# Two seams ahead of the MLPs taken block by block, with the weight parts after the first squares

## The chip, the cores and the metric

The kernel runs on one core of a Trainium2 chip. The metric is the device time of one execution in microseconds (us), less is better. A core has TensorE (PE, matrix products), VectorE (DVE), ScalarE (ACT), GpSimd (POOL) and SyncE (SP, which issues most of the DMAs here). Each engine works through its own list of instructions in order; they wait for each other by semaphores.

## What is computed

Two models in a row on 256 tokens of width 1024, in float32: a first one of two layers (a state space mixer and an attention with chosen keys, each followed by an MLP), and a second one with one layer. The change touches the two places where a mixer ends and the MLP begins:

```python
def rms_norm(x, g):
    y = xf * lax.rsqrt(jnp.mean(xf * xf, axis=-1, keepdims=True) + NORM_EPS)
    return (y * g.astype(jnp.float32)).astype(x.dtype)

def sq_relu_mlp(h, w1, w2):
    a = jax.nn.relu(h @ w1)
    return (a * a) @ w2

    for i in range(DEPTH):                      # DEPTH = 2, D_FF = 4096
        pre = rms_norm(h, norm_g[i, 0])
        mix = s5_mixer(pre, ...) if i % 2 == 0 else dsa_mixer(pre, att_w_in[j], att_w_out[j])
        h = h + rms_norm(mix, norm_g[i, 1])
        ff = sq_relu_mlp(rms_norm(h, norm_g[i, 2]), mlp_w1[i], mlp_w2[i])
        h = h + rms_norm(ff, norm_g[i, 3])
```

## The kernel before

**Products in parts.** Each float32 number is split into a high part that PE's fast float32 format (fp32r) holds and the rest: `HI` and `LO` for weights, `XH` and `XL` (the two planes of the tile X2, "X" in the rows) for the normed input, `HH` and `HL` for the hidden values. A product is three matmuls, high x high, high x low and low x high.

**Weights.** They come in pieces of 1 MB, two parts a and b of 512 KB each, into the two slots of `raw`. ACT copies each part into `HI` (L1426, `hi_next`, `hi_to(n)` up to piece n), DVE makes the low part of a and POOL that of b (L464, `low_part`; DVE by `lo_next`, `lo_to`; POOL by `upto`). `HI` and `LO` hold four pieces; a slot is free for ACT when PE has counted the piece that was there as done (`piece_done`). SP asks for the piece after next when the low parts of a slot of `raw` are done. Pieces 3 and 4 belong to the mixer's last product of layer 0, pieces 5 and 6 are the first two of the first MLP; P_ATT + 9 to P_ATT + 12 are the attention's last product, P_ATT + 13 and P_ATT + 14 the first two of the second MLP.

**A seam.** When the sum `acc` (two blocks of 128 tokens by 1024) is complete, these steps follow for each block tb: ACT squares the halves of acc and adds them up (L1442, `squares`, `post_block`), POOL makes `rstd` of that (L508 nv and L509, `row_rstd`), DVE multiplies acc by the gain into `y` (L2010, `scaled`) and adds y times rstd to `h` (L2017, `residual`). Then the next norm: ACT squares of h (L1442, `pre_block`), POOL rstd, DVE y from h (L1988, `pre_block`). PE turns y by eight transposes per block (L717, `norm_transpose`, in four quarters of 4 transposes), ACT copies them to XH (L1471, `xT_high`), DVE makes XL (L2002, `xT_low`), and PE goes on. While PE waits it runs fillers on zeros (L678, `keep_busy`), 20 in front of the first quarter ahead of an MLP.

**Two forms of seam.** Most norms are in the tuple `BY_BLOCK` or not. In the form by block (DVE's and ACT's `by_block`, used behind both MLPs) the first block goes through the whole chain and PE begins on it while the second is still on its way. Ahead of both MLPs the plain form is used: `post` for both blocks, then `pre` for both, then all four quarters. There ACT and DVE make the parts of the next two pieces (`hi_to(6)`, `lo_to(6)`, or P_ATT + 14) ahead of the seam, and POOL ahead of its rstd, by `upto`.

**The MLP.** Sixteen chunks of 256 hidden units. The up product of a chunk is `ch_wide`: for two columns groups j and eight k one matmul of HI with both planes of X2 (512 columns, L651) and one of LO with XH (256 columns, L653). The down product (`down`, L699) adds to acc, which `clear_acc` (L682) sets to zero. The first chunk's up product is alone, then they alternate.

**Numbers of the seams.** "First seam" is ahead of the first MLP (the span's 100 to 120 us), "template" is the existing seam by block between the first MLP and the attention (288 to 307 us), "third seam" is ahead of the second MLP (431 to 452 us).

## Time and profile before

| | us |
|---|---|
| median of 3 runs (lowest, highest) | 1326.11 (1323.52, 1328.61) |
| the profiled execution | 1326.4 |
| its span in the profile | 1324.4 |
| PE busy | 1263.8 |
| DVE busy | 987.9 |
| ACT busy | 682.8 |
| POOL busy | 426.0 |

The span is the time from the first to the last instruction in the trace; what the device counts around it is 2.0 us. Busy time of PE contains fillers on zeros.

### The profile page before, as it was taken

The page shows a single profiled execution, that of the slowest core. Times are in us where ns is not written, and L with a number is a line of the kernel's source. Part 1 is how long each engine was busy: PE and PEld are TensorE (multiplying, and loading weights), DVE is VectorE, ACT ScalarE, POOL GpSimd, SP SyncE. Part 2 cuts the span into 40 slices and gives each one's busy share as a digit, 9 for nine tenths or more (in the row PEclk, how much of TensorE's full clock was granted, in tenths as well). Part 3 has the DMA queues.
Part 4 walks back from the last instruction along what each step waited for, and adds up shares of the span by engine and source line. Part 5 has one row for each costly group of instructions (what it writes and reads, how often), then busy time and mean ns, then how long its engine had stood idle before and what let it go on. Part 6 is the DMA issues. An engine that isn't in the chain of part 4 may idle for free.

```text
span 1324.4 us, 20666 instructions
## 1 busy us (share of the span) xinstructions
PE 1263.8 (95%) x7609; PEld 1080.6 (82%) x7609; DVE 987.9 (75%) x1429; ACT 682.8 (52%) x1157; POOL 426.0 (32%) x223
## 2 busy tenths in 40 slices
PE   6999999998889999999999999999999999999998
PEld 5876888876667688887778888798999967899997
DVE  7886777776875677777586754478888875799997
ACT  5765444444455544444464544255556633555553
POOL 5014444443202444444354311220000013355543
PEclk9999999999989999999999999999999999999999
DMA  7035655545113466654456533255545424366663
GB/s 216 29 124 179 191 190 190 190 136 191 64 64 97 158 191 190 190 190 132 145 190 191 166 91 95 80 144 160 154 132 169 148 80 127 98 191 190 190 190 111
DMA packets 166363, 197.03 MB, mean 149 GB/s; under 512 B 9982, under 2 KB 131326, under 8 KB 166270
## 3 DMA queue, kind: packets, MB, share of 16 engines
q1 hardware_dynamic: 164939, 191.48, 47.0%
q10 hardware_dynamic: 1362, 4.74, 1.1%
q8 instruction: 39, 0.64, 0.2%
q14 instruction: 23, 0.18, 0.0%
HBM read 195.14 MB, written 1.05 MB: 148 GB/s over the span
## 4 chain that ended last, share of the span: by engine, by line
PE 80%; DVE 10%; ACT 4%; DMA 3%; issue 2%; POOL 1%; SPq 0%; DVEq 0%; ACTq 0%
PE acc L699 22%; PE wk L651 9%; PE wk L613 9%; PE wk L614 8%; PE wk L615 8%; PE wk L653 5%; PE wk L678 2%; PE wk L1181 1%; PE acc L613 1%; DVE LO L464 1%; PE acc L914 1%; PE acc L1207 1%; PE acc L615 1%; PE acc L614 1%; PE acc L678 1%
## 5 line engine op out<-in xcount | busy, mean ns | idle before, releaser
L464 POOL TENSOR_TENSOR LO<-raw,HI 128x1024 fp32r<-128x1024 f32 (+1 forms) x162 | 387.7, 2400 | 615.3 <-ACT HI L1426 538.8
L1426 ACT ACTIVATE HI<-raw 128x1024 fp32r<-128x1024 f32 (+3 forms) x382 | 365.8, 995 | 130.5 <-PE acc L699 37.4
L464 DVE TENSOR_TENSOR LO<-raw,HI 128x1024 fp32r<-128x1024 f32 (+1 forms) x160 | 261.9, 1640 | 96.7 <-ACT HI L1426 96.5
L613 PE MATMUL wk<-X,HI 128*128 128x256 f32 x784 | 225.1, 287 | 5.8 <-ACT arena L1854 3.2
L614 PE MATMUL wk<-X,HI 128*128 128x256 f32 x784 | 222.4, 284 | 0.0
L615 PE MATMUL wk<-X,LO 128*128 128x256 f32 x784 | 222.3, 284 | 0.0
L651 PE MATMUL wk<-X,HI 128*128 128x512 f32 x512 | 182.4, 399 | 2.5 <-DVE X L2002 2.5
L613 PEld LDWEIGHTS wk<-X,HI 128*128 128x128 f32 x784 | 150.7, 192 | 9.7 <-issue 5.3
L614 PEld LDWEIGHTS wk<-X,HI 128*128 128x128 f32 x784 | 150.9, 193 | 1.0
L615 PEld LDWEIGHTS wk<-X,LO 128*128 128x128 f32 x784 | 150.9, 192 | 0.0
L653 PE MATMUL wk<-X,LO 128*128 128x256 f32 x512 | 143.7, 281 | 0.0
L699 PE MATMUL acc<-HI,HH 128*128 128x512 f32 x392 | 122.5, 394 | 2.5 <-DVE HL L2584 1.8
L699 PE MATMUL acc<-LO,HH 128*128 128x512 f32 x392 | 121.2, 390 | 0.0
L699 PE MATMUL acc<-HI,HL 128*128 128x512 f32 x392 | 120.9, 390 | 0.0
L651 PEld LDWEIGHTS wk<-X,HI 128*128 128x128 f32 x512 | 96.2, 188 | 26.3 <-issue 2.9
L653 PEld LDWEIGHTS wk<-X,LO 128*128 128x128 f32 x512 | 96.7, 189 | 1.1
L613 PE MATMUL wk<-HI,X 128*128 128x512 f32 x208 | 84.2, 405 | 4.2 <-DVE X L2002 4.2
L699 PEld LDWEIGHTS acc<-LO,HH 128*128 128x128 f32 x392 | 73.6, 188 | 16.0
L699 PEld LDWEIGHTS acc<-HI,HL 128*128 128x128 f32 x392 | 73.6, 188 | 15.7
L2260 DVE TENSOR_TENSOR HL<-arena,HH 128x512 fp32r<-128x512 f32 x32 | 84.0, 2624 | 2.8 <-ACT HH L1619 2.8
L699 PEld LDWEIGHTS acc<-HI,HH 128*128 128x128 f32 x392 | 69.4, 188 | 17.0 <-DVE HL L2584 2.6
L614 PE MATMUL wk<-LO,X 128*128 128x512 f32 x208 | 82.6, 397 | 0.0
(394 smaller groups left out, 2127.5 us busy)
## 6 DMA issues: line engine op xcount, KB each, us to landing
raw<-in_mlp_w SPq DMA_DIRECT2D x128, 512.0 KB, 3.8
raw<-in_w_in SPq DMA_DIRECT2D x100, 512.0 KB, 4.1
raw<-in_w_up SPq DMA_DIRECT2D x44, 512.0 KB, 4.0
raw<-in_w_down SPq DMA_DIRECT2D x44, 256.0 KB, 3.3
raw<-in_att_w_in SPq DMA_DIRECT2D x16, 512.0 KB, 4.2
raw<-in_w_ssd_proj SPq DMA_DIRECT2D x16, 512.0 KB, 3.8
raw<-in_att_w_out SPq DMA_DIRECT2D x8, 512.0 KB, 3.6
raw<-in_w_out SPq DMA_DIRECT2D x8, 512.0 KB, 3.6
```

Source lines behind the costliest of these rows:

```text
L464: tensor_tensor(LO[:, s, cs], raw[:, s % 2, "ab".index(part), 0:m], HI[:, s, cs].bitcast(F32), ALU.subtract).then_inc(S(f"lo_{part}"), 1)
L613: mm(o, lh, rh, start=start, stop=False, skip_group_check=skip)
L614: mm(o, lh, rl, start=False, stop=False, skip_group_check=skip)
L615: return mm(o, ll, rh, start=False, stop=stop, skip_group_check=skip)
L651: mm(o, HI[:, s, w:w + P], X2[:, k, :, :].rearrange("p r t -> p (r t)"), start=k == 0, stop=False, skip_group_check=True)
L653: last = mm(o[:, 0:SEQ], LO[:, s, w:w + P], XH[:, k, :], start=False, stop=k == KD - 1, skip_group_check=True)
L678: mm(o, zero_bf[:, 0:P], zero_bf[:, :], start=True, stop=True, skip_group_check=True)
L699: last = mm(acc[:, tb, n * 512:(n + 1) * 512], lhs[:, ts], w[:, s, c:c + 512], start=begin, stop=end, skip_group_check=True)
L914: last = mm(acc[:, tb, n * 512:(n + 1) * 512], lhs[:, par, kk, ts], w[:, slots[par], c:c + 512], start=False, stop=end, skip_group_check=True)
L1181: last = mm(wkf[:, o:o + K], qT2[hs, gi * 4 + hd // 2, tb * P:(tb + 1) * P], kT2[hs, gi * 4 + hd // 2, 0:K], start=True, stop=True)
L1426: A(HI[:, s, j * m:(j + 1) * m], raw[:, s % 2, j, 0:m], ACT.Copy).then_inc(S(f"hi_{part}"), 1)
L2260: TT(HL[:, par, :, :], sq_b[:, par, :].rearrange("p (j t) -> p j t", j=2), HH[:, par, :, :].bitcast(F32), ALU.subtract).then_inc(S("hid_lo ...
```

## The change

It makes both plain seams seams by block. On ACT and DVE `by_block` gets the number of the last piece whose parts are to be made inside it: ACT makes the HI parts behind the squares of acc's first block, DVE its LO parts behind the first `scaled`; there DVE also does the second residual ahead of the first low part of X. POOL's `row_rstd` takes both norms of a seam, block by block. PE takes the first up chunk in two halves of 128 tokens by a new function `ch_block`, with 10 fillers ahead of the first and 3 ahead of the second half, and takes the attention's last two pieces block by block. DVE's parameters of the second model (`block2_params`) go from the first seam to behind the first hidden chunk of the first MLP.

```diff
-        BY_BLOCK = (3, 4, 7, 8)
+        BY_BLOCK = range(1, 9)
...
             upto(6)
-            row_rstd(1)
-            row_rstd(2)
+            row_rstd(1, 2)
...
+            def ch_block(s, bank, tb, norm):
+
+                ts = slice(tb * P, (tb + 1) * P)
+                for j in range(2):
+                    o = wk[:, bank + j, :].rearrange("p (r t) -> p r t", r=2)
+                    for k in range(KD):
+                        w = k * 256 + j * P
+                        if j == 0:
+                            xT_wait(norm, tb, k)
+                        mm(o[:, :, ts], HI[:, s, w:w + P], X2[:, k, :, ts], start=k == 0, stop=False, skip_group_check=True)
+                        last = mm(o[:, 0, ts], LO[:, s, w:w + P], XH[:, k, ts], start=False, stop=k == KD - 1,
+                                  skip_group_check=True)
+                return last
...
-                norm_transpose(1 + 2 * layer, 20, 2)
-                base = layer * MC
+                base, n = layer * MC, 1 + 2 * layer
+                norm_transpose(n, 10, 0, (0, 1))
+                s = arrived()
+                for tb in range(TB):
+                    if tb == 1:
+                        norm_transpose(n, 3, 0, (2, 3))
+                    last = ch_block(s, 0, tb, n)
+                used(last)
+                clear_acc()
...
-            for p in range(2, 4):
-                s = arrived()
-                used(down(s, lambda kk: (XH[:, 2 * p + kk, :], XL[:, 2 * p + kk, :]), p == 3))
+            last_slots = [arrived(), arrived()]
+            for tb in range(TB):
+                for p in range(2, 4):
+                    last = out_half(last_slots[p - 2], p, tb)
+                    if tb == 1:
+                        used(last)
+                if tb == 0:
+                    last.then_inc(S("acc_first"), 1)
...
-            def by_block(j, n, last_piece, nt):
+            def by_block(j, n, last_piece, nt, pieces=0):
 
                 post_block(n, last_piece, 0)
+                hi_to(pieces)
                 pre_block(j, 0)
                 post_block(n, last_piece, 1)
                 xT_high(nt, (0, 1))
...
-            hi_to(6)
-
-            post(1, 4)
+            by_block(0, 1, 4, 1, 6)
...
-            hi_to(P_ATT + 14)
-            post(3, P_ATT + 12)
+            by_block(2, 3, P_ATT + 12, 3, P_ATT + 14)
             mlp(1, P_ATT + 13)
...
-            def by_block(j, e, n):
+            def by_block(j, e, n, pieces=0):
 
                 scaled(j, e, 0)
+                lo_to(pieces)
                 residual(e, 0)
                 pre_block(n, e + 1, 0)
                 scaled(j, e, 1)
-                xT_low(n, (0, 1))
-                residual(e, 1)
+                if pieces:
+                    residual(e, 1)
+                    xT_low(n, (0, 1))
+                else:
+                    xT_low(n, (0, 1))
+                    residual(e, 1)
...
-            lo_to(6)
-            post(0, 1)
+            by_block(0, 1, 1, 6)
+
+            def block2_params():
...
                 hidden_low(0, 0)
+                if layer == 0:
+                    block2_params()
```

How the order moves. A row is line, operation, what is written and read, and the semaphores that it waits for; `acc_first` counts first blocks of acc that are complete, `loaded` DMAs, `hi` and `lo` parts. Lines are those of each kernel.

ACT in the third seam, before:

```order
212 L1426 ACTIVATE HI<-raw 128x1024 [waits loaded_a0,piece_done]
213 L1426 ACTIVATE HI<-raw 128x1024 [waits loaded_b0]
214 L1426 ACTIVATE HI<-raw 128x1024 [waits loaded_a1,piece_done]
215 L1426 ACTIVATE HI<-raw 128x1024 [waits loaded_b1]
216 L1442 ACTIVATE arena,ssq<-acc 128x512 [waits ssq_ready,acc_first] x2
217 L1442 ACTIVATE arena,ssq<-acc 128x512 [waits ssq_ready,piece_done] x2
218 L1442 ACTIVATE arena,ssq<-h 128x512 [waits ssq_ready,h_ready] x4
219 L1471 ACTIVATE X<-wk 128x4x128 [waits xT_psum] x4
```

The same place in the change:

```order
214 L1463 ACTIVATE arena,ssq<-acc 128x512 [waits ssq_ready,acc_first] x2
215 L1447 ACTIVATE HI<-raw 128x1024 [waits loaded_a0,piece_done]
216 L1447 ACTIVATE HI<-raw 128x1024 [waits loaded_b0]
217 L1447 ACTIVATE HI<-raw 128x1024 [waits loaded_a1,piece_done]
218 L1447 ACTIVATE HI<-raw 128x1024 [waits loaded_b1]
219 L1463 ACTIVATE arena,ssq<-h 128x512 [waits ssq_ready,h_ready] x2
220 L1463 ACTIVATE arena,ssq<-acc 128x512 [waits ssq_ready,piece_done] x2
221 L1487 ACTIVATE X<-wk 128x4x128 [waits xT_psum] x2
222 L1463 ACTIVATE arena,ssq<-h 128x512 [waits ssq_ready,h_ready] x2
223 L1487 ACTIVATE X<-wk 128x4x128 [waits xT_psum] x2
```

The four copies moved from ahead of the wait for acc's first block to behind its squares. The first seam has the same move.

POOL in the third seam, the same in both kernels (the x3 are the attention's last piece and the two pieces of the MLP):

```order
63 L464 TENSOR_TENSOR LO<-raw,HI 128x1024 [waits hi_b] x3
64 L508 TENSOR_SCALAR nv<-ssq 128x1 [waits ssq_ready]
65 L509 TENSOR_TENSOR rstd<-nv,half 128x1 [waits pool_step]
66 L508 TENSOR_SCALAR nv<-ssq 128x1 [waits ssq_ready]
67 L509 TENSOR_TENSOR rstd<-nv,half 128x1 [waits pool_step]
```

Nothing moved here but what the second pair is for: the second block of acc before, the first block of h in the change.

DVE in the first seam, in the change (before, the LO part in row 145, and the parameters, stand ahead of row 143, and both blocks' residuals ahead of the first product y<-h):

```order
141 L464 TENSOR_TENSOR LO<-raw,HI 128x1024 [waits hi_a]
142 L2230 TENSOR_TENSOR headall<-cst 128x32 [waits consts_in]
143 L2022 TENSOR_TENSOR y<-acc,gpost 128x512 [waits ssq_ready,gpost_in]
144 L2022 TENSOR_TENSOR y<-acc,gpost 128x512 [waits ssq_ready]
145 L464 TENSOR_TENSOR LO<-raw,HI 128x1024 [waits hi_a,dve_step]
146 L2029 SCALAR_TENSOR_TENSOR h<-y,rstd,h 128x512 [waits rstd_ready]
147 L2029 SCALAR_TENSOR_TENSOR h<-y,rstd,h 128x512
148 L2000 SCALAR_TENSOR_TENSOR y<-h,rstd,gpre 128x512 [waits rstd_ready,gpre_in]
```

DVE's low part of the second piece moved between the scaling of the first block and its residual.

## Rows read from the trace of the kernel before

**Rows 1.** Page, part 1: busy time of an engine, share, instructions

```profile
PE 1263.8 (95%) x7609; PEld 1080.6 (82%) x7609; DVE 987.9 (75%) x1429; ACT 682.8 (52%) x1157; POOL 426.0 (32%) x223
```

**Rows 2.** Chain of waits in the first seam: start, us, what

```profile
110.66 1.42 DVE y L1988 x2
```

**Rows 3.** Timeline, first seam: start, us, engine, line, operation, [idle before <- releaser]

```profile
100.68 0.60 ACT L1442 ACTIVATE arena<-acc 128x512 f32<-128x512 f32 x1
...
100.79 2.40 POOL L464 TENSOR_TENSOR LO<-raw,HI 128x1024 fp32r<-128x1024 f32 x1 [2.89 <-ACT HI L1426]
...
103.20 4.49 PE L678 MATMUL wk<-zero_bf 128*128 128x512 bf16 x20
...
104.35 1.42 DVE L2017 SCALAR_TENSOR_TENSOR h<-y,rstd,h 128x512 f32<-128x512 f32 x2 [1.59 <-POOL rstd L509]
...
113.75 3.91 ACT L1426 ACTIVATE HI<-raw 128x1024 fp32r<-128x1024 f32 x4 [0.33 <-issue]
...
114.01 0.47 PE L651 MATMUL wk<-X,HI 128*128 128x512 f32 x1 [1.23 <-DVE X L2002]
...
115.84 5.82 POOL L464 TENSOR_TENSOR LO<-raw,HI 128x1024 fp32r<-128x1024 f32 x2 [5.28 <-ACT HI L1426]
...
119.74 1.04 PE L682 MATMUL acc<-zero_bf 128*128 128x512 bf16 x4
```

**Rows 4.** Timeline, the template seam by block

```profile
288.47 0.60 ACT L1442 ACTIVATE arena<-acc 128x512 f32<-128x512 f32 x1 [1.98 <-PE acc L914]
...
290.89 1.41 DVE L2017 SCALAR_TENSOR_TENSOR h<-y,rstd,h 128x512 f32<-128x512 f32 x2 [0.34 <-POOL rstd L509]
...
294.21 1.41 DVE L1988 SCALAR_TENSOR_TENSOR y<-h,rstd,gpre 128x512 f32<-128x512 f32 x2 [1.91 <-POOL rstd L509]
...
295.54 1.28 DVE L2010 TENSOR_TENSOR y<-acc,gpost 128x512 f32<-128x512 f32 x2
...
298.08 1.29 DVE L2002 TENSOR_TENSOR X<-wk,X 128x512 fp32r<-128x512 f32 x2 [1.26 <-ACT X L1471]
298.92 0.47 PE L613 MATMUL wk<-HI,X 128*128 128x512 f32 x1 [1.14 <-DVE X L2002]
...
304.49 1.04 PE L717 MATMUL wk<-cst,y 128*128 128x128 f32 x8
...
306.50 0.50 PE L613 MATMUL wk<-HI,X 128*128 128x512 f32 x1 [0.98 <-DVE X L2002]
```

**Rows 5.** Timeline, third seam, ACT and PE

```profile
422.69 2.01 ACT L1426 ACTIVATE HI<-raw 128x1024 fp32r<-128x1024 f32 x2 [2.57 <-PE acc L1069]
...
425.21 0.61 PE L699 MATMUL acc<-HI,X 128*128 128x512 f32 x2
...
433.57 0.60 ACT L1442 ACTIVATE arena<-acc 128x512 f32<-128x512 f32 x1 [6.15 <-PE acc L699]
...
436.09 4.49 PE L678 MATMUL wk<-zero_bf 128*128 128x512 bf16 x20
...
445.94 0.47 PE L651 MATMUL wk<-X,HI 128*128 128x512 f32 x1 [1.23 <-DVE X L2002]
...
451.57 1.04 PE L682 MATMUL acc<-zero_bf 128*128 128x512 bf16 x4
```

**Rows 6.** Chain of waits in the first MLP: time that PE takes for each matmul

```profile
121.13 0.23 PE wk L651
121.36 0.12 PE wk L653
```

**Rows 7.** Timeline of PE, then the windows view: length, busy PE, PEld, DVE, ACT, POOL, clock, DMA

```profile
324.94 0.54 PE L937 MATMUL acc<-cst,arena 128*128 128x128 f32 x2 [3.35 <-ACT arena L1648]
...
325.00:328.60 3.60, 3.60 (x10) 2.90 (x11) 0.00 (x0) 0.67 (x2) 1.78 (x1) 0.53 0.91 290
```

**Rows 8.** Timeline of DVE, then chain of waits, first MLP chunk

```profile
122.91 0.69 DVE L2260 TENSOR_TENSOR HL<-arena,HH 128x512 fp32r<-128x512 f32 x1 [0.70 <-ACT HH L1619]
...
126.33 5.48 PE acc L699 x24
```

More of the change, by code:

```diff
@@ L558, in _ @@
             upto(P_ATT + 14)
-            row_rstd(5)
-            row_rstd(6)
+            row_rstd(5, 6)
             upto(P_ATT + 16)
@@ L641, in back_turned, with ch_wide @@
                 return last
-            def ch_wide(s, bank, norm=None):
+            def ch_block(s, bank, tb, norm):
[10 more added lines that the diff above has]
+                return last
+            def ch_wide(s, bank):
                 for j in range(2):
@@ L648, in ch_wide @@
                         w = k * 256 + j * P
-                        if norm is not None and j == 0:
-                            xT_wait(norm, 1, k)
                         mm(o, HI[:, s, w:w + P], X2[:, k, :, :].rearrange("p r t -> p (r t)"), start=k == 0, stop=False,
@@ L881, in mlp_up @@
                     s = arrived()
-                    used(ch_wide(s, 2 * par, norm=1 + 2 * layer if isinstance(c, int) and c == 0 else None))
+                    used(ch_wide(s, 2 * par))
                 def mlp_down(c, par, end=False):
@@ L1065, in out_half @@
                     q = 2 * p + kk
-                    for lhs, w, begin in ((OH, HI, kk == 0 and p == 0), (OH, LO, False), (OL, HI, False)):
+                    hi, lo = (OH, OL) if p < 2 else (XH, XL)
+                    for lhs, w, begin, end in ((hi, HI, q == 0, False), (hi, LO, False, False), (lo, HI, False, q == KD - 1)):
                         for n in range(2):
@@ L1069, in out_half @@
                             last = mm(acc[:, tb, n * 512:(n + 1) * 512], lhs[:, q, ts], w[:, s, c:c + 512],
-                                      start=begin, stop=False, skip_group_check=True)
+                                      start=begin, stop=end, skip_group_check=True)
                 return last
@@ L1450, in post_block @@
                     squares(acc, tb, n, sem, count)
-            def post(n, last_piece):
-                for tb in range(TB):
-                    post_block(n, last_piece, tb)
             def pre_block(j, tb):
@@ L2018, in residual @@
                         .then_inc(S("h_ready"), 1)
-            def post(j, e):
-                for tb in range(TB):
-                    scaled(j, e, tb)
-                    residual(e, tb)
-            def by_block(j, e, n):
+            def by_block(j, e, n, pieces=0):
                 scaled(j, e, 0)
+                lo_to(pieces)
                 residual(e, 0)
@@ L2229, in _ @@
-            TS(gpall[:, :, G_WB:G_WB + 4], cw[:, :, 16:24].rearrange("p k g -> p g k"), 0.5, None, ALU.mult)
-            TS(gpall[:, :, G_WC:G_WC + 4], cw[:, :, 24:32].rearrange("p k g -> p g k"), 0.5, None, ALU.mult)
-            TS(gpall[:, :, G_BB], cols[:, 2, R_CB + 16:R_CB + 24], 0.5, None, ALU.mult)
-            TS(gpall[:, :, G_BC], cols[:, 2, R_CB + 24:R_CB + 32], 0.5, None, ALU.mult)
-            for j, f in enumerate((0.5, 1.0)):
-                for k in range(3):
-                    blk, at = (3, k * 44) if k < 2 else (4, 0)
-                    TS(fpall[:, :, 4 * j + k], cols[:, blk, at + FC * j:at + FC * (j + 1)], f, None, ALU.mult)
-                last = TS(fpall[:, :, 4 * j + 3], cols[:, 2, R_FB + FC * j:R_FB + FC * (j + 1)], f, None, ALU.mult)
@@ L2242, in mlp @@
             def mlp(layer, first):
-                pre(1 + 2 * layer, 2 + 4 * layer)
-                xT_low(1 + 2 * layer)
                 base = layer * MC
```

32 lines of the change are left out of this document (18 added, 14 removed).

## The prediction

> **What bounds the kernel now.** The page comes first: PE is busy for 95% of the span [rows 1], so time is lost or gained only where PE stands still. In the MLPs themselves PE runs matmul behind matmul; what is left are the seams, the stretches where a sum is normalised, added to h, normalised again and turned for the next product. The chain of waits shows for the seam ahead of the first MLP that the end goes through DVE and POOL there and not through PE [rows 2]. Then the timelines. In the first seam the last matmul of the product ahead ends when the filler begins, 103.20, and the up product begins at 114.01 [rows 3]: 10.8 us of filler, transposes and standstill. In the third (ahead of the second MLP) it is 436.09 to 445.94, 9.9 us [rows 5]. These two are what the change rebuilds. Between them lies a seam that has its shape already, the one from the first MLP to the attention [rows 4]; it is my template for every step of the new ones.
>
> **The terms that don't change.** Names: S is the start of ScalarE's squares of acc's first token block, R the start of DVE's first residual, Q the start of DVE's first pre-norm product. With nothing in between the template has R = S + 2.42 (288.47 to 290.89) and Q = R + 3.32 (290.89 to 294.21) [rows 4].
>
> **The weight parts behind the first squares.** This is the largest term. Before, ScalarE's four HI copies of the first two up pieces were made while PE was still busy with the product ahead: at 422.69 in the third seam [rows 5], and ahead of S in the first. POOL's LO parts followed at once. In the changed order the copies stand behind the first two squares, and those wait for acc's first block. ScalarE is not the worst of it: POOL's order is the same as before, both LO parts first and then the four pairs of nv and rstd. So rstd of the first block, on which the first residual waits, now comes behind squares, two HI pairs and two LO parts, one after the other. The trace has this very group once, after the first seam: HI x4 from 113.75, POOL's two LO parts 115.84 + 5.82 = 121.66 [rows 3]. From the start of the copies to POOL's end are thus 7.91 us. From POOL's end to the residual are 1.16 (100.79 + 2.40 = 103.19 to 104.35) [rows 3]. Two squares of 0.60 with their reads take some 1.3. So R = S + 1.3 + 7.9 + 1.16 = S + 10.4, against 2.42 in the template: 8.0 us more on the path, in each of the two seams. It could be 1 us less each, if POOL's parts take 2.40 as at 100.79 and not 2.91. DVE's own LO parts and its wait for the first copy lie beside POOL's and cost nothing more.
>
> **By blocks.** First seam: S stays at 100.68, since the two pieces ahead are still taken one by one. Third seam: PE takes both last pieces for the first block and then for the second. Acc's first block was complete after 36 matmuls (425.21 to S at 433.57) and will be after 24: 24 x 0.227 = 5.45, so 430.66, and with the 0.2 that S was behind its matmuls, S = 430.85 [rows 5]. That gives 2.7 us.
>
> From Q on DVE goes: pre-norm (next start 1.33 later, 294.21 to 295.54), scaled block 1 (about 1.3), residual 1 (about 1.3), then the low part of X, after whose start PE begins 0.84 later (298.08 to 298.92) [rows 4]. So PE's first half chunk begins at Q + 4.8. In the template the low part goes ahead of the residual; here it waits 1.3 longer, and the second block comes as much earlier, which PE's work on the first hides.
>
> **The chunk in halves.** Before it is 16 pairs of 0.23 and 0.12 [rows 6], 114.01 to 119.74 = 5.7 us. After it is 32 pairs, of 256 and of 128 columns. The 256-column one is a 0.117 matmul as now. No fast row has a 128-column moving operand in fp32r with new weights, so I bound it: half of 0.117 is 0.058 if only columns count, 0.117 if the weight load counts (every 0.12 matmul here brings 128x128 new weights), 0.23 (the 512-column price) if short ones are punished. I take 0.117, because the shortest matmul in this stream is the nearest row, and the weights that it loads are the same. One half is then 16 x 0.234 = 3.7 us and both 7.5: 1.8 us more than before, with ends of -1.9 and +3.7 per seam around that.
>
> The Trainium skill, page "TensorE: Matmul & The Clock Gate", section "Back-to-back issue gap", gives about 81 ns for each matmul of 128 columns in a stream with weight loads; its section on LDWEIGHTS gives columns over 1.2 GHz, an estimate of 107 ns for 128. By the first the time would be 64 x 0.036 = 2.3 us under my forecast, by the second it stays within 0.7 of it; the change's saving in columns would thus not be a saving in time. No run here has shown it yet.
>
> **The clock.** After a standstill of 3.35 us the granted clock was 0.53 over the next 3.6 us, the lower level of 1.2 GHz [rows 7]. The new seams have a longer hole: ten fillers of 0.225 (4.49 for 20 [rows 3]) instead of twenty, and then nothing until the first y. That is 105.5 to Q + 0.8 = 115.2 in the first seam and 438.3 to 445.3 in the third. I expect the first half chunk to start at the lower level and to lose half of some 3.4 us, 1.7 us; bounds 0 and 3.7 (the whole half).
>
> **First seam in sum.** S 100.68, R 111.05, Q 114.4, PE begins at 119.2, half chunk 3.7 + 1.7 to 124.6, three fillers to 125.3, transposes until PE goes on 2.0 (304.49 to 306.50 [rows 4]) at 127.3, second half to 131.0. Before: 119.74 [rows 3]. Loss 11.3 us.
>
> **Third seam in sum.** S 430.85, R 441.2, Q 444.5, PE 449.3, 454.7, 455.4, 457.4, end 461.1. Before: 451.57 [rows 5]. Loss 9.5 us.
>
> **Parameters moved.** DVE's 20-odd small instructions for the second block's parameters leave the first seam, where DVE was waiting anyway, and stand behind the first hidden chunk. There DVE was done at 123.60, 2.7 us ahead of the down product at 126.33 [rows 8]; the block comes behind that and can only delay the next chunk, whose cover is of the same order. I take 0.5 us, bounds 0 and 4. The new order of the four rstd pairs and the later requests to the DMA queue cost nothing: the next two pieces are asked for when the LO parts are done (109.9 and 440.0), and the copies that need them come 17 us later.
>
> **Sum.** 11.3 + 9.5 + 0.5 = 21.3 us. The profiled execution took 1326.4 (span 1324.4 and 2.0 around it), and the median of the runs is 1326.11, so the profile stands for them. 1326.4 + 21.3 = 1347.7.
>
> **Rivals.** (1) *The copies are no obstacle* (the other side). If rstd of block 0 did not come behind the LO parts, R = S + 2.42. First seam: R 103.1, Q 106.4, PE 111.2, half 114.9, 115.6, 117.6, end 121.3, that is +1.6. Third: R 433.3, Q 436.6, 441.4, 445.1, 445.8, 447.8, 451.5, that is -0.1. The clock would hold, as the holes are those of before. Time 1328, and 1324 if short matmuls cost 0.058. It decides when the eight parts end before S + 1.3; they can't start before S in the order printed above. For it speaks only that a seam of this shape works without them [rows 4]. Chance 0.08. (2) *Slow PE on top.* Short matmuls at 0.23 (+7.3), or the lower clock over all of the first halves and into the second (+4 to +8). It asks only for a later recovery than in [rows 7]. 1352 to 1360, about 1356. Chance 0.15. (3) *The clock holds and POOL is quick*: 3.4 and 2 less, and cheap short matmuls a further 3.8, 1338 to 1342. It is the low end of the forecast's own case. Chance 0.12. (4) That the seams overlap still better than the template and the kernel gains over 0.5%: it would have to save 6.6 us where even rival 1 saves nothing. Chance 0.03.
>
> **How the numbers follow.** Forecast 1347.7, in its own case 1342 to 1352, chance 0.62. Low end of the range: rival 3, 1338. High end: rival 2, 1357. What is left out is rival 1, rival 4 and the tail of rival 2. A measurement of this kernel can tell about 0.5%, 6.6 us, from no change. Slower by more than that is the forecast and rivals 2 and 3: 0.89. Within it: rival 1, 0.08. Faster: 0.03.
>
> **What would show it.** ScalarE's HI x4 directly behind two squares at 102 and 432; POOL idle until then, two LO parts of 2.4 to 2.9 and only then nv; the first residual at about 111 and 441; PE waiting 7 to 10 us for y and starting the half chunk at a granted clock near 0.5; pairs 0.23 apart once it is at 1.0. If the residual comes within 3 us of the squares, the main term is wrong; if the pairs are 0.17 or 0.35 apart, the price of the short matmul.

## The result, and the profile after

| | median of five runs | profiled execution: span |
|---|---|---|
| before | 1326.11 us (1323.52 to 1328.61) | 1324.4 us |
| changed | 1348.53 us (1340.44 to 1351.12) | 1338.5 us |

The medians differ by 22.4 us: the change makes the kernel slower. The ratio estimated from all runs is 1.0156 with a 95% interval of [1.0131, 1.0181], about 21 us (the quotient of the two medians alone is 1.0169). Both kernels were measured again beside the experiments below: 1347.25 against 1327.59 us, 1.0147 [1.0120, 1.0175].

PE's sum on the page hardly moved: 1263.3 us against 1263.8 in [rows 1]. The loss must be time in which PE stands still, or does the same at a lower clock; the sum can't tell the two apart, since the change also runs fewer fillers. First the page:

```profile
PE 1263.3 (94%) x7630; PEld 1086.9 (81%) x7655; DVE 998.8 (75%) x1429; ACT 681.6 (51%) x1157; POOL 430.3 (32%) x223
```

The timeline of the changed kernel, first seam (start, us, engine, line, operation, in brackets the idle time before and what ended it). Its rows of before are [rows 3].

```profile
100.94 0.60 ACT L1463 ACTIVATE arena<-acc 128x512 f32<-128x512 f32 x1 [9.71 <-PE acc L709]
...
102.10 3.89 ACT L1447 ACTIVATE HI<-raw 128x1024 fp32r<-128x1024 f32 x4
...
104.33 2.34 DVE L2230 TENSOR_TENSOR headall<-cst 128x32 fp32r<-128x32 f32 x1
106.60 1.27 DVE L2022 TENSOR_TENSOR y<-acc,gpost 128x512 f32<-128x512 f32 x2
107.91 2.10 DVE L464 TENSOR_TENSOR LO<-raw,HI 128x1024 fp32r<-128x1024 f32 x1
110.86 1.41 DVE L2029 SCALAR_TENSOR_TENSOR h<-y,rstd,h 128x512 f32<-128x512 f32 x2 [0.85 <-POOL rstd L509]
...
104.27 4.66 POOL L464 TENSOR_TENSOR LO<-raw,HI 128x1024 fp32r<-128x1024 f32 x2 [42.60 <-ACT HI L1447]
109.02 1.15 POOL L508 TENSOR_SCALAR nv<-ssq 128x1 f32<-128x1 f32 x1
110.26 0.57 POOL L509 TENSOR_TENSOR rstd<-nv,half 128x1 f32<-128x1 f32 x1
...
114.98 1.97 PE L727 MATMUL wk<-cst,y 128*128 128x128 f32 x8 [9.19 <-DVE y L2000]
118.99 0.55 PE L650 MATMUL wk<-X,HI 128*128 128x256 f32 x1 [2.04 <-DVE X L2014]
...
130.84 1.04 PE L692 MATMUL acc<-zero_bf 128*128 128x512 bf16 x4
...
149.38 0.73 PE L709 MATMUL acc<-HI,HH 128*128 128x512 f32 x2 [0.85 <-DVE HL L2271]
```

The chain of waits can be read off these rows. The squares of acc's first block start at 100.94, as before. ACT's four HI copies stand behind them, POOL's two LO parts behind those, and only at 109.02 does POOL come to nv and at 110.26 to rstd, for which DVE's residual waits. PE waits 9.19 us for y, turns it, waits 2.04 us more and starts the half chunk at 118.99. Before, the whole chunk started at 114.01 [rows 3] and needed 5.7 us; this one is over at 130.84, where `clear_acc` begins.

The third seam, rows that answer to [rows 5]:

```profile
440.24 0.60 ACT L1463 ACTIVATE arena<-acc 128x512 f32<-128x512 f32 x1 [10.72 <-PE acc L1085]
...
443.47 5.84 POOL L464 TENSOR_TENSOR LO<-raw,HI 128x1024 fp32r<-128x1024 f32 x2 [31.09 <-ACT HI L1447]
449.41 0.30 POOL L508 TENSOR_SCALAR nv<-ssq 128x1 f32<-128x1 f32 x1
...
450.38 1.42 DVE L2029 SCALAR_TENSOR_TENSOR h<-y,rstd,h 128x512 f32<-128x512 f32 x2 [3.27 <-POOL rstd L509]
...
454.51 1.97 PE L727 MATMUL wk<-cst,y 128*128 128x128 f32 x8 [6.70 <-DVE y L2000]
458.52 0.55 PE L650 MATMUL wk<-X,HI 128*128 128x256 f32 x1 [2.04 <-DVE X L2014]
...
471.19 1.04 PE L692 MATMUL acc<-zero_bf 128*128 128x512 bf16 x4
```

The half chunk itself at the two levels of the clock. Columns of the windows view (second fence): length, busy time of PE, PEld, DVE, ACT, POOL, granted clock, DMA share, GB/s.

```profile
121.58 0.52 PE L650 MATMUL wk<-X,HI 128*128 128x256 f32 x1
...
122.01 0.52 PE L650 MATMUL wk<-X,HI 128*128 128x256 f32 x1
...
122.79 0.33 PE L650 MATMUL wk<-X,HI 128*128 128x256 f32 x1
...
123.02 0.34 PE L650 MATMUL wk<-X,HI 128*128 128x256 f32 x1
```

```profile
103.20:120.00 16.80, 5.51 (x24) 3.51 (x25) 13.41 (x15) 7.91 (x17) 9.71 (x10) 0.67 0.36 125
...
450.00:460.00 10.00, 3.45 (x15) 3.08 (x16) 6.98 (x11) 5.12 (x14) 3.73 (x7) 0.52 0.26 89
```

Read the starts, not the durations, since durations overlap. A pair takes 0.43 us while the lower level of 1.2 GHz is granted (121.58 to 122.01) and 0.23 at 2.4 GHz (122.79 to 123.02). In the first seam the pairs are slow until 122.4, in the third until 463.7. The windows around them have a granted clock of 0.67 and 0.52; between 118.9 and 122.4 alone it is 0.50.

**A measure for each seam.** From S, the start of the squares of acc's first block, to the first `clear_acc` matmul (line 692, before line 682) is the length of a seam that no drift elsewhere touches. Before, it is 119.74 - 100.68 = 19.06 us in the first seam and 451.57 - 433.57 = 18.00 in the third. Changed, it is 29.90 and 30.95. In the third S comes 2.7 us earlier in its stream by the new order of attention's last pieces, so its loss is 12.95 - 2.7 = 10.2 us; the first seam's is 10.8. With 1.0 us behind the first seam (below) that is 22.0. In the table every kernel but the first has these 2.7 us in its third-seam length; at equal S the kernel before would stand there with 20.70.

| kernel | first seam | third seam | median, us |
|---|---|---|---|
| before | 19.06 | 18.00 | 1326.11 |
| changed | 29.90 | 30.95 | 1348.53 |
| changed, once more | 30.14 | 30.96 | 1347.25 |
| parts ahead | 23.64 | 20.70 | 1330.45 |
| POOL's rstd first | 30.08 | 30.11 | 1342.67 |
| filler ahead of the transposes | 31.30 | 30.00 | 1346.71 |
| filler in both holes | 28.16 | 28.38 | 1347.31 |
| the same, once more | 28.2 | 28.4 | 1343.13 |
| low part over 256 columns | 30.72 | 31.07 | 1352.1 (one execution) |
| first chunk in one piece | 30.2 | 30.5 | 1344.73 |
| parameter block back | 33.20 | 30.79 | 1351.1 (one execution) |
| parts ahead, both holes filled | 21.96 | 20.95 | 1328.49 |
| the same and two more edits | 21.20 | 19.83 | 1326.27 |
| and the parameter block back | 21.2 | 19.8 | 1324.03 |

A length with one decimal is one where the trace lacks the first record of `clear_acc`; it is counted from the start of the matmul ahead and the 0.06 us that lie between the two elsewhere.

The rest of the time differs from execution to execution. Windows of before, of the changed kernel and of the changed kernel once more, in this order; the column that matters is the clock, third from the end:

```profile
310.00:330.00 20.00, 16.65 (x85) 13.76 (x85) 12.54 (x19) 8.10 (x10) 9.85 (x4) 0.91 0.81 262
```

```profile
310.00:330.00 20.00, 17.96 (x95) 15.19 (x96) 14.13 (x19) 9.22 (x16) 5.85 (x5) 1.00 0.51 162
...
640.00:735.00 95.00, 92.82 (x441) 75.77 (x441) 66.21 (x109) 48.72 (x70) 41.83 (x25) 1.00 0.56 179
```

```profile
640.00:735.00 95.00, 90.80 (x424) 73.60 (x423) 62.74 (x108) 46.77 (x68) 39.25 (x24) 0.98 0.54 171
```

Matched by the starts of ScalarE's HI copies, which come in the same order in each kernel, the changed kernel is 12.1 us behind the kernel before in the first MLP and 9.3 us behind when the last product of attention begins (it lacks the 0.91 that before has at 310 to 330: 2.8 us given back). In the second MLP it is 19.5 us behind, at the end 14. In the second execution the last figure is 20, since it has, as before had, a stretch of lower clock between 640 and 735, where the first has none. For this reason seams are compared by their own rows, and where two medians differ by less than some 4 us, the seams decide and not the medians.

### The profile page after: what moved, and what is told of

Its sections match the earlier page's. It is cut to its first block, busy times and chain, and to the rows that moved or that the text cites. A ratio compares the mean times of both kernels' runs of the same rounds, so it can differ in the third digit from the quotient of the medians.

```text
span 1338.5 us, 20731 instructions
## 1 busy us (share of the span) xinstructions
PE 1263.3 (94%) x7630; PEld 1086.9 (81%) x7655; DVE 998.8 (75%) x1429; ACT 681.6 (51%) x1157; POOL 430.3 (32%) x223
## 4 chain that ended last, share of the span: by engine, by line
PE 80%; DVE 9%; ACT 4%; issue 2%; DMA 2%; POOL 1%; SPq 0%; DVEq 0%; ACTq 0%; POOLq 0%
PE acc L709 22%; PE wk L611 9%; PE wk L613 9%; PE wk L612 9%; PE wk L661 8%; PE wk L663 4%; PE wk L688 2%; PE acc L611 1%; PE wk L1202 1%; ACT HI L1447 1%; PE acc L929 1%; PE acc L1085 1%; PE acc L1228 1%; PE acc L612 1%; PE acc L613 1%
## 5 line engine op out<-in xcount | busy, mean ns | idle before, releaser
L464 POOL TENSOR_TENSOR LO<-raw,HI 128x1024 fp32r<-128x1024 f32 (+1 forms) x162 | 391.8, 2426 | 625.4 <-ACT HI L1447 585.0
L613 PE MATMUL wk<-X,LO 128*128 128x256 f32 x784 | 221.8, 283 | 0.0
L661 PE MATMUL wk<-X,HI 128*128 128x512 f32 x480 | 170.9, 399 | 0.0
L611 PEld LDWEIGHTS wk<-X,HI 128*128 128x128 f32 x784 | 150.2, 192 | 11.2 <-issue 5.7
L612 PEld LDWEIGHTS wk<-X,HI 128*128 128x128 f32 x784 | 150.3, 192 | 1.0
L613 PEld LDWEIGHTS wk<-X,LO 128*128 128x128 f32 x784 | 150.3, 192 | 0.0
L663 PE MATMUL wk<-X,LO 128*128 128x256 f32 x480 | 134.7, 281 | 0.0
L661 PEld LDWEIGHTS wk<-X,HI 128*128 128x128 f32 x480 | 90.2, 188 | 22.1
L663 PEld LDWEIGHTS wk<-X,LO 128*128 128x128 f32 x480 | 90.6, 189 | 1.1
```

The source lines that it names most:

```text
L464: tensor_tensor(LO[:, s, cs], raw[:, s % 2, "ab".index(part), 0:m], HI[:, s, cs].bitcast(F32), ALU.subtract).then_inc(S(f"lo_{part}"), 1)
L611: mm(o, lh, rh, start=start, stop=False, skip_group_check=skip)
L612: mm(o, lh, rl, start=False, stop=False, skip_group_check=skip)
L613: return mm(o, ll, rh, start=False, stop=stop, skip_group_check=skip)
L661: mm(o, HI[:, s, w:w + P], X2[:, k, :, :].rearrange("p r t -> p (r t)"), start=k == 0, stop=False, skip_group_check=True)
L663: last = mm(o[:, 0:SEQ], LO[:, s, w:w + P], XH[:, k, :], start=False, stop=k == KD - 1, skip_group_check=True)
```

## The experiments

Each is the changed kernel with one edit, if not said otherwise. The ratios are to the kernel before, run beside it.

**The change once more**, no edit.

> The changed kernel once more, since its profiled execution (1340.4) lies 8 us under its median (1348.5). Theory: the two seams cost 12.1 and 10.1 us in every execution and the difference lies outside of them, in stretches at the lower granted clock: the seams in this profile again lose 12 and 10 within 0.5 us each, and the whole is 1340 to 1351. Rival: the seams themselves vary; then one of the two moves by several us between the profiles.

Measured: 1347.25 us, ratio 1.0147 [1.0120, 1.0175]. The seams are 30.14 and 30.96 us, within 0.3 of the first profile. So the theory holds: what varies lies outside of them.

**Parts ahead of the squares.**

```diff
+            hi_to(6)
             by_block(0, 1, 4, 1, 6)
...
+            hi_to(P_ATT + 14)
             by_block(2, 3, P_ATT + 12, 3, P_ATT + 14)
...
+            lo_to(6)
             by_block(0, 1, 1, 6)
...
+            lo_to(P_ATT + 14)
             by_block(2, 5, 3, P_ATT + 14)
```

> The weight parts of the next two pieces made ahead of both seams again, on ScalarE and VectorE; all else as in the change. Theory (the parts are what costs): the residual comes 2.4 to 3.7 us after the first squares and not 9.9, PE starts the first half about 8 us earlier in each seam, the lower clock is gone, and the time is 1326 to 1331. Rival (the block form and the halved chunk cost): the time stays above 1340.

Measured: 1330.45 us, 1.0029 [1.0009, 1.0048]. One move gives back 16.8 of the 19.7 us that the change costs in that comparison. Timelines of this kernel, first seam (up to 108.91) and third:

```profile
101.22 2.41 POOL L464 TENSOR_TENSOR LO<-raw,HI 128x1024 fp32r<-128x1024 f32 x1 [3.03 <-ACT HI L1447]
...
104.79 1.41 DVE L2031 SCALAR_TENSOR_TENSOR h<-y,rstd,h 128x512 f32<-128x512 f32 x2 [1.68 <-POOL rstd L509]
...
108.91 1.77 PE L727 MATMUL wk<-cst,y 128*128 128x128 f32 x8 [3.04 <-DVE y L2002]
...
433.93 0.60 ACT L1463 ACTIVATE arena<-acc 128x512 f32<-128x512 f32 x1 [3.43 <-PE acc L1085]
...
436.34 1.41 DVE L2031 SCALAR_TENSOR_TENSOR h<-y,rstd,h 128x512 f32<-128x512 f32 x2 [0.33 <-POOL rstd L509]
...
444.47 0.36 PE L650 MATMUL wk<-X,HI 128*128 128x256 f32 x1 [2.09 <-DVE X L2016]
```

In the third seam R = S + 2.41, the 2.42 of the template [rows 4], and its 20.70 us are exactly the 18.00 of before and the 2.7 that S is earlier: by blocks and in halves this seam gains nothing and loses nothing. The first seam stays 4.6 us longer than before, where my rival had 1.6. Two things are in that. POOL's second LO part still runs until 103.6, so R is S + 3.74. And the first half chunk ran in part at the lower clock: its pairs are 0.43 us apart until 116.4.

**POOL's rstd of the first block ahead of its LO parts**, ACT and DVE as in the change.

```diff
-            def row_rstd(*es):
+            def row_rstd(*es, pieces=()):
-                for tb, e in itertools.product(range(TB), es):
+                for i, (tb, e) in enumerate(itertools.product(range(TB), es)):
+                    if 1 <= i <= len(pieces):
+                        upto(pieces[i - 1])
...
-            upto(6)
-            row_rstd(1, 2)
+            row_rstd(1, 2, pieces=(5, 6))
...
-            upto(P_ATT + 14)
-            row_rstd(5, 6)
+            upto(P_ATT + 12)
+            row_rstd(5, 6, pieces=(P_ATT + 13, P_ATT + 14))
```

> As the change, but POOL makes the first block's rstd before its low part of the first piece, and the second rstd before that of the second piece. Theory as in the prediction (VectorE's parts lie beside POOL's and ScalarE's copies are not the worst): the first residual comes 5 to 6 us after the squares' start, and each seam gains about 4 us, 1340 or a little under. Rival (VectorE's own parts and its wait for the first copy are as long): the residual moves by under 1 us in the first seam, where VectorE's chain ended at 110.0 and POOL's at 110.8, and by about 4 us in the third: 1343 to 1345.

Measured: 1342.67 us, 1.0135 [1.0095, 1.0175]. The seams are 30.08 and 30.11: nothing in the first, 0.8 us in the third. rstd is there early, yet the time stays. The timeline of the third seam says why:

```profile
441.49 0.56 POOL L511 TENSOR_TENSOR rstd<-nv,half 128x1 f32<-128x1 f32 x1
...
443.89 2.74 DVE L464 TENSOR_TENSOR LO<-raw,HI 128x1024 fp32r<-128x1024 f32 x1 [0.60 <-ACT HI L1448]
446.55 1.40 DVE L2030 SCALAR_TENSOR_TENSOR h<-y,rstd,h 128x512 f32<-128x512 f32 x2
...
449.71 2.34 POOL L464 TENSOR_TENSOR LO<-raw,HI 128x1024 fp32r<-128x1024 f32 x1
...
449.85 3.42 DVE L2001 SCALAR_TENSOR_TENSOR y<-h,rstd,gpre 128x512 f32<-128x512 f32 x2 [1.90 <-POOL rstd L511]
```

DVE's own LO parts stand in front of the residual and end some 4.5 us after rstd, so R is S + 6.8 and not S + 2.4. Then POOL's second LO part falls beside DVE's product, which takes 3.42 us and not 1.42. In the first seam it is the same, with R = S + 8.1. So the theory's 5 to 6 us fell, and the rival was right in kind, not in size: the residual moved by 1.8 us in the first seam and 3.3 in the third, and most of that was lost again. Moving the parts for POOL alone isn't enough.

**Filler ahead of the transposes**: 48 and 38 small matmuls on zeros where 10 stood.

```diff
-                norm_transpose(n, 10, 0, (0, 1))
+                norm_transpose(n, 48 - 10 * layer, 0, (0, 1))
```

> As the change, but 48 fillers ahead of the first seam's first half and 38 ahead of the third's, in place of 10, so that PE works through its wait. Theory (the lower clock is from the hole): granted clock 1.0 over the first halves, pairs of the first half 0.23 apart and not 0.43 at the start, 1.7 to 2.5 us less per seam, 4 us less in all, 1342 to 1346. Rival (the clock costs nothing here since the second half waits for the second block's chain): time as the change.

Measured: 1346.71 us, 1.0138 [1.0105, 1.0171]; seams 31.30 and 30.00. My theory fell. In sum nothing is won. In the first seam the transposes now ran at the full clock, and the half chunk behind them was slower than before, all but its last pair 0.43 us apart. Timeline and windows:

```profile
115.04 1.32 PE L727 MATMUL wk<-cst,y 128*128 128x128 f32 x8 [1.00 <-DVE y L2000]
119.04 0.55 PE L650 MATMUL wk<-X,HI 128*128 128x256 f32 x1 [2.68 <-DVE X L2014]
```

```profile
103.20:118.00 14.80, 12.14 (x59) 5.48 (x57) 11.96 (x13) 6.88 (x14) 8.91 (x8) 1.00 0.43 142
118.00:126.00 8.00, 6.96 (x33) 6.95 (x34) 2.91 (x5) 1.06 (x4) 0.86 (x2) 0.57 0.02 4
```

So the short hole of 2.68 us behind the transposes matters too. In the third seam, behind one of 2.69 us, the first five pairs were still 0.23 us apart and the next ones 0.43, until 470.3 (granted clock 1.00 from 466 to 467, 0.50 from 467.3 to 470.2).

**Filler in both holes**: as the last, and 10 more ahead of the half chunk.

```diff
+                keep_busy(wk[:, 3, :], 10)
                 for tb in range(TB):
```

> Small matmuls on zeros fill both idle stretches of PE ahead of the first half chunk: 48 (first seam) and 38 (third seam) of them instead of 10 ahead of the transposes, as in the run with fillers before, and 10 more (about 2.2 us) between the transposes and the half chunk. Theory, that the idle time of 2.0 to 2.7 us right behind the transposes still brought the lower granted clock: all 16 pairs of the first half then run 0.23 us apart (3.7 us instead of 6.8 at the first seam and 6.4 at the third), and the seams cost some 2.5 to 3 us less each: 1347 - 5.5 = 1341.5 us. Rival, that what slows the half chunk is not PE's own idleness (its operands or the engines beside it): the pairs stay 0.43 us apart in spite of a busy PE, and the time stays at 1345 to 1348 us.

Measured: 1347.31 us over four runs, 1.0149 [1.0127, 1.0171]. But the seams are 28.16 and 28.38, 4.3 us less than in the changed kernel, and the clock is full throughout:

```profile
103.20:118.50 15.30, 13.93 (x67) 6.33 (x66) 12.47 (x15) 7.39 (x17) 8.91 (x8) 1.00 0.43 138
118.50:122.40 3.90, 3.83 (x33) 3.83 (x34) 2.03 (x4) 0.18 (x2) 0.86 (x2) 1.00 0.02 6
```

Rows and median contradict each other, so the same kernel was measured again, with more executions:

> The kernel with both idle stretches of PE filled, once more with more rounds. In its profile the whole of both seams is at the full clock and the seams cost 4.2 us less than in the changed kernel (+10.1 and +8.0 us instead of +12.3 and +10.1), yet its median was 1347.3 us over four runs, no less than the changed kernel's 1347.25. Theory, that the gain is real and four runs were too few: the median comes to 1342.5 to 1344.5. Rival, that in most executions the gain is given back in lower-clock stretches elsewhere (its profile has one between 300 and 345 us, granted clock 0.96, which the changed kernel lacks): it stays at 1346 to 1348, and the profile again has such a stretch.

Measured: 1343.13 us over six runs, 1.0116 [1.0086, 1.0147]; seams 28.2 and 28.4, and the granted clock of 300 to 345 us is 1.00 in this profile. With the rows of the seams this speaks for the theory: the lower clock costs some 4 us in both seams together. Yet the two medians of this one kernel differ by as much, and the total alone would not have shown it.

**The short matmul made long**: the matmul on LO over 256 columns and not 128.

```diff
-                        last = mm(o[:, 0, ts], LO[:, s, w:w + P], XH[:, k, ts], start=False, stop=k == KD - 1,
+                        last = mm(o[:, :, ts], LO[:, s, w:w + P], X2[:, k, :, ts], start=False, stop=k == KD - 1,
```

> In the half chunks the matmul on the low weight part works on 256 columns (both parts of the input) instead of 128; the output is not the reference's, and it has nearly the time of the short one if columns do not set it. The term of the prediction was 0.117 us for the short one. Theory 1, that a pair of matmuls is set by its two weight loads and not by its 256 + 128 columns: at the full clock a pair stays near 0.234 us, as the sum of two long ones had been taken from the wide chunks (2 x 0.117 = 0.234) already, and the seams stay within 0.3 us. Theory 2, that columns set it: 384 columns take 0.232 now, so 512 would take 0.31, and each half chunk grows by 1.2 us, 4.9 us in the four. One look; the two are told by the rows of the half chunks, not by the total.

Measured (one execution, timeline of the second half chunk):

```profile
128.33 0.28 PE L650 MATMUL wk<-X,HI 128*128 128x256 f32 x1
128.45 0.28 PE L651 MATMUL wk<-X,LO 128*128 128x256 f32 x1
128.57 0.28 PE L650 MATMUL wk<-X,HI 128*128 128x256 f32 x1
```

A pair takes 0.24 us with 512 columns and 0.23 with 384. Theory 1 holds for the pair: a third more columns is nearly free. That the two weight loads set the pair is the reading that fits; no run took the loads away. At the lower level a pair takes 0.43 us with either (121.54 to 121.96 here). The first seam, 30.72, is 0.6 us longer than in the changed kernel and not within the theory's 0.3, because its first half chunk stayed at the lower level for eleven pairs and not eight. The third is 31.07. The total, 1352.1, is one execution, and most of what it has over 1347 lies outside the seams.

**The first chunk in one piece** behind all sixteen transposes (`ch_wide` now also waits for X of the norm).

```diff
-                norm_transpose(n, 10, 0, (0, 1))
+                norm_transpose(n, 10, 3)
                 s = arrived()
-                for tb in range(TB):
-                    if tb == 1:
-                        norm_transpose(n, 3, 0, (2, 3))
-                    last = ch_block(s, 0, tb, n)
-                used(last)
+                used(ch_wide(s, 0, n))
```

> The first up chunk of both MLPs in one piece again (16 pairs over 512 and 256 columns behind all sixteen transposes), all else as in the changed kernel. It prices the two token halves. Theory, that they are worth about nothing here: the second block's y (120.15 in the profile of the changed kernel) lets its transposes end at 122.9 and the chunk begin at 124.1; its 5.7 us with some 1.7 for the lower clock end at 131.5 where the halves ended at 130.8, the third seam likewise: 1347.3 + 1.3 = 1348.5 us. Rival 1, that the halves hide much: with the chunk wholly at the lower clock the end is 135, 1355 us. Rival 2, that their extra 1.8 us of matmuls cost in full and the whole chunk runs at the full clock: 129.8, 1345.3 us.

Measured: 1344.73 us, 1.0136 [1.0096, 1.0176]; seams about 30.2 and 30.5. The chunk began at 123.21, and its pairs were 0.64 us apart until 127.8:

```profile
123.21 0.77 PE L663 MATMUL wk<-X,HI 128*128 128x512 f32 x1 [0.48 <-DVE X L2012]
...
124.42 0.41 PE L665 MATMUL wk<-X,LO 128*128 128x256 f32 x1
124.63 0.63 PE L663 MATMUL wk<-X,HI 128*128 128x512 f32 x1
```

The halves hide nothing that they don't cost again: in seam length one piece is level within 0.5 us, in either seam. At the lower clock a wide pair (0.64) is far cheaper than the two pairs (0.86) that do its work. The total is the one of rival 2, but not for its reason: the chunk did not run at the full clock. By the rows it ended at 131.1, theory 131.5.

**The parameter block back** ahead of the first seam.

```diff
+            block2_params()
             by_block(0, 1, 1, 6)
...
-                if layer == 0:
-                    block2_params()
```

> Only the parameter block goes back ahead of the first seam, in the changed kernel's order, where it stands between the low part with headall (106.6) and the scaled product. Theory 1, from VectorE's rows: its 4 us push the scaled product to 110.5 and the second low part to 111.8, so that the first residual comes at 113.8 instead of 110.86, after which VectorE and not POOL is last: the seam loses 2.9 us and wins back the 0.85 us wait of PE for HL. Theory 2, that the move only cost those 0.85 us: VectorE's part stays hidden behind POOL's and the residual is at 110.9, the steady shift 0.85 us less. One look; the rows tell.

Measured (one execution, timeline of DVE):

```profile
106.69 2.30 DVE L2238 TENSOR_SCALAR gpall<-cols 128x32 f32<-128x32 f32 x1
...
110.58 1.29 DVE L2022 TENSOR_TENSOR y<-acc,gpost 128x512 f32<-128x512 f32 x2
111.91 1.23 DVE L464 TENSOR_TENSOR LO<-raw,HI 128x1024 fp32r<-128x1024 f32 x1
113.05 1.41 DVE L2029 SCALAR_TENSOR_TENSOR h<-y,rstd,h 128x512 f32<-128x512 f32 x2
```

This is theory 1: the scaled product comes at 110.58, and the residual follows the LO part at 113.05 (forecast 113.8), with no wait for POOL left, where it was at 110.86. The seam is 33.20 us long, 3.3 more than in the changed kernel. Matched by the HI copies, this kernel is 14.3 us behind before in the first MLP, against 12.1. Given the parts behind the squares, moving the block away was right: it costs 0.85 to 1.0 where it stands now, and some 3 here.

**Parts ahead and both holes filled**: the four lines of the second experiment, 24 and 14 fillers ahead of the transposes, 8 ahead of the half chunk.

```diff
-                norm_transpose(n, 10, 0, (0, 1))
+                norm_transpose(n, 24 - 10 * layer, 0, (0, 1))
...
+                keep_busy(wk[:, 3, :], 8)
                 for tb in range(TB):
```

> The weight parts made ahead of both seams again (as in the run at 1330.5 us), and PE filled: 24 (first seam) and 14 (third) small matmuls instead of 10 ahead of the first transposes, and 8 between them and the first half chunk. Theory: of the 5.9 us that the first seam still took more than before in that run, 1.5 us were the lower clock over transposes and half chunk, so this seam comes to +4.4, the third stays at -0.3, and the total falls to about 1329 us, still 2 to 3 above the kernel before (the first seam's rest being the order by blocks, POOL's one low part and the two half chunks). Rival, that the filled matmuls only displace the clock loss to elsewhere: 1330 to 1332 us.

Measured: 1328.49 us, 1.0002 [0.9986, 1.0018], as the theory had it. The first seam fell from 23.64 to 21.96, at the full clock; the third didn't, 20.95, as it had held the clock anyway.

**The same and two more edits**: the second block's transposes inside the first half chunk, and POOL's first rstd ahead of LO part 6.

```diff
                         last = mm(o[:, 0, ts], LO[:, s, w:w + P], XH[:, k, ts], start=False, stop=k == KD - 1,
                                   skip_group_check=True)
+                    if between and j == 0:
+                        between()
...
-                    if tb == 1:
-                        norm_transpose(n, 3, 0, (2, 3))
-                    last = ch_block(s, 0, tb, n)
+                    last = ch_block(s, 0, tb, n, (lambda: norm_transpose(n, 0, 0, (2, 3))) if tb == 0 else None)
...
-            upto(6)
-            row_rstd(1, 2)
+            upto(5)
+            row_rstd(1, 2, pieces=(6,))
```

> As the run before (parts ahead of both seams, PE filled), and two more edits: the second block's eight transposes stand between the two column halves of the first half chunk rather than behind it, without the three small matmuls; and at the first seam POOL makes the first block's rstd ahead of the last low part. Theory: the second half chunk no longer waits for the block's X products behind the transposes (0.98 us at either seam) and POOL's 2.4 us low part no longer delays the first residual (1.3 us): 1329 - 2 - 1.3 = 1325.7 us, level with the kernel before. Rival, that the low part then slows VectorE's product beside it (3.42 instead of 1.42 us, as in the run with rstd first) and the transposes wait inside the half chunk: 1328 to 1330 us.

Measured: 1326.27 us, 0.9992 [0.9975, 1.0008]; seams 21.20 and 19.83. The third seam shows what the transposes inside save, 1.1 us (20.95 to 19.83). The first lost only 0.8, as POOL's edit gave part of it back: the residual began 1.3 us earlier against S, but took 3.42 us beside the LO part, so the next product came at S + 7.76 (108.66) where it had been S + 7.06. The rival's mechanism for POOL is in the rows, though the total lies near the theory's 1325.7.

```profile
103.18 2.36 POOL L464 TENSOR_TENSOR LO<-raw,HI 128x1024 fp32r<-128x1024 f32 x1
...
103.33 3.42 DVE L2034 SCALAR_TENSOR_TENSOR h<-y,rstd,h 128x512 f32<-128x512 f32 x2 [0.35 <-POOL rstd L511]
```

**And the parameter block back.**

```diff
+            block2_params()
             lo_to(6)
             by_block(0, 1, 1, 6)
...
-                if layer == 0:
-                    block2_params()
```

> The run at 1326.3 us (parts ahead of both seams, PE filled, second block turned inside the first half chunk, POOL's first rstd ahead of the last low part), and the parameter block back ahead of the first seam, where VectorE then has 2.7 us of idle time between two low parts. Theory: PE's wait of 0.28 us for HL at 140.05 goes, nothing else moves, 1326.0 us, within the measurement of the kernel before and of the run without the block: this order comes level, not ahead. Rival, that the seam by blocks can beat the old one once all is in place: 1323 or less.

Measured: 1324.03 us, 0.9971 [0.9949, 0.9993]; the wait for HL is gone. One of the twelve executions took 4069 us, which nothing here explains; the ratio leaves it out, and the median of the other eleven is 1322.69. This kernel is some 0.3% ahead of the kernel before. The interval just excludes no change, but 0.3% is less than the 0.5% of the prediction. The rows don't show the seams ahead: the first is 21.2 us against 19.06, 2.1 more, and the third 19.8 against 20.70 at equal S, 0.9 less. So the rival, that the seam by blocks beats the old one, is not shown; only the third seam is truly better.

## Why the prediction was right, and where it missed

Forecast 1347.7 with 1338 to 1357, measured 1348.53 and 1347.25. Step by step:

- **Parts behind the squares**, R = S + 10.4: 9.92 in the first seam and 10.14 in the third. The pieces of it are not all mine. In the first seam POOL took 4.66 for both parts, as my lower case had it, but its nv then took 1.15 and not 0.30. That the parts behind the squares are the cause is shown by the run with the parts ahead, which moved nothing else. What failed is the sentence that DVE's own LO parts "lie beside POOL's and cost nothing more". In the first seam DVE's second LO part (107.91 to 110.01) ran beside that slow nv; with the parameters back it came later, and nv took 0.38. In the third seam, where DVE was done at 447.12, nv took 0.30. So it cost some 0.8 us there even with POOL last. And POOL is last by a thin margin: DVE waits 0.85 us for it in the first seam and 3.27 in the third, and nothing of that is left once POOL is first or, in the first seam, the parameters are put back.
- **S 2.7 earlier in the third seam**: 440.24 less the 9.3 that this kernel was behind there is 430.9, forecast 430.85.
- **Q and the half chunk's start**: Q = R + 3.32 in both, the half chunk at Q + 4.81 and Q + 4.82, forecast 3.32 and 4.8.
- **The price of the short matmul**: pair 0.232 at the full clock, forecast 0.234. The two terms in it were both off and cancel, for HI to LO is 0.17 and LO to HI 0.06: the sum is right by luck as far as it rests on them. The longer variant shows that the pair and not each matmul has a price here. By the Trainium skill, page "TensorE: Matmul & The Clock Gate", section "Back-to-back issue gap", 81 ns for a matmul of 128 columns beside the 0.117 us of the one of 256 would give an estimate of 0.20 for a pair, and by its section "LDWEIGHTS (loading the stationary operand)" 0.107 for each of the two loads would give an estimate of 0.21. The rows have 0.23, over both, and they decide.
- **The lower clock**, 1.7 per seam, bounds 0 and 3.7: filling both holes saves 1.7 to 2.0 in the first seam (29.90 and 30.14 against 28.16) and 2.6 in the third (30.95 against 28.38). The size was near, the reason was not complete. I put it down to the long hole ahead of the first y; filling that alone won nothing in sum, since the hole behind the transposes, then 2.7 us long, was followed by the lower clock too. Filling that second hole alone was not tried.
- **Parameters**, 0.5: PE's wait for HL is 0.85 us (149.38, and the same in the second profile). By the HI copies the whole stretch behind the first seam costs 1.0, half of it more than forecast.
- **Sums**: first seam 10.8 (forecast 11.3), third 10.2 (forecast 9.5). With the parameters (1.0, forecast 0.5) that is 22.0 against 21.3: one part was too high and two too low, and they cancel in part. That the forecast meets the measured median within 1 us is luck too, as two medians of one kernel were 4 us apart here.
- **Rival 1**, the copies no obstacle, 1328: with the parts ahead it came to 1330.45, +4.6 and 0.0 in the seams where I had +1.6 and -0.1. I had left POOL's second LO part out of the first seam's path, though [rows 3] show it there in the kernel before (R = S + 3.67), and the clock did not hold there as I had said.

What I did not forecast is how much the rest of the kernel varies: the five executions of the changed kernel spread over 10.7 us, while its seams agree within 0.3 in the two profiles. The profiled execution was 14 us behind that of before, the median 22. What decides whether such a stretch comes at 310, 640 or 910 us stays open. Of the six profiles with more filler in the seams four had the clock lower between 300 and 345 us (0.92 to 0.96), as before had, and two did not. Two kernels without more filler, the chunk in one piece and the parameter block back, had it too (0.96), so a trade of the one for the other is not shown.

## What to carry to other kernels

A producer that is put behind a wait "because it isn't needed yet" drags all that its consumers have queued behind it: here the copies on ScalarE were cheap, and what they held up was a 1 us normalisation behind 5 us of work in POOL's queue. Before splitting a chunk to start earlier, look who is last for its first half; where the block by block order needs the same chain of four engines, halves buy little. And when PE must wait, look at every hole on the way, the short one between transposes and product too, before adding filler.

## What the runs showed of the hardware

- Matmuls of 256 and of 128 fp32r columns with new weights alternate 0.17 and 0.06 us apart; with 256 and 256 it is 0.12 and 0.12. The sum is 0.23 and 0.24 at a granted clock of 1.00, and 0.43 in both cases at the lower level.
- Some DVE operations slow down beside POOL's LO part: the product of two halves 3.42 us and not 1.42, a 128x32 parameter operation 2.34 where it has 0.19 alone. The delay is about what is left of POOL's instruction: 103.18 + 2.36 is 105.54, 2.2 us after the residual's start at 103.33. The product y<-acc,gpost at 106.60, which reads PSUM, took its usual 1.27 us beside the same kind of POOL work. The other way round, POOL's nv of 128x1 took 1.15 us and not 0.30 beside DVE's LO part. By the Trainium skill, page "SBUF — State Buffer", section "SBUF: two separate sides", VectorE and GpSimd share a pair of SBUF ports that one instruction holds to its end, and VectorE wants it for two inputs from SBUF; these rows agree with it.
- A hole of 2.68 us was followed by 15 pairs at the lower level, though PE was at the full clock ahead of it (filler and transposes, granted clock 1.00). After one of 2.69 us in the same kernel's third seam five pairs came at the full level and the next eight or so at the lower. A hole of 2.09 us, in the third seam with the parts ahead, was followed by the full clock.
